# Encoder layer with attention: where VectorE scales a head's two halves by the reciprocal row sums

### What is the reference?

```
def one_block(qblk):
    s = einsum('bqkgd,bskd->bkgqs', qblk, k) * scale
    p = softmax(s, axis=-1)
    return einsum('bkgqs,bskd->bqkgd', p, v)
...
pool_out = pool_mixer(u, pool_w, pool_scale)
attn_out = block_attention(q, k, v)
mix = concatenate([pool_out, attn_out], axis=-1) @ w_out
x = x + rms_norm(mix, ln_mix_post)
```

### Which lines change?

`o_scale` of an even half head (the first half of a head) is called four steps later, at `u` 7 of the next head in place of `u` 3. That of an odd half head is called two steps later, at `u` 1 of the head after the next in place of `u` 7 of the next. In the last step both halves of head 14 are scaled. Nothing else is edited: all transfers, sums and waits stay in their places in the other engines' lists.

```
                 if s % 4 == 0 and s >= 4:
                     row_scales(s // 4 - 1)
-                if s % 4 == 3 and s >= 11:
-                    o_scale((s - 11) // 4)
+                if u == 7 and h >= 1:
+                    o_scale(2 * h - 2)
+                if u == 1 and h >= 2 or s == NSTEP - 1:
+                    o_scale(2 * h - 3 if u == 1 else 2 * h - 1)
```

### Where does the old version spend its time?

The page is one execution under the profiler, slowest core; times in us unless marked ns, Lnnn a source line. Parts: engine busy times, 40 slices in busy tenths (PEclk is TensorE's granted clock), DMA queues, the critical chain, the costliest instruction groups (busy, mean ns, idle before and its releaser), DMA issues.

```text
span 2371.2 us, 29645 instructions
## 1 busy us (share of the span) xinstructions
PE 2305.7 (97%) x10928; PEld 1907.5 (80%) x10928; DVE 1684.8 (71%) x1754; ACT 1038.1 (44%) x1539; POOL 951.7 (40%) x557
## 2 busy tenths in 40 slices
PE   8999999999999989999999999899999999999999
PEld 7888787877778868888887888788788888877877
DVE  5766788888755687676766555888889965575852
ACT  4433788888744453333333222444343333233221
POOL 0000345555423655444443566344456534550210
PEclk9999999999999999999999999999999999999999
DMA  5222233232268884453547867564457587676432
GB/s 198 72 73 97 87 59 74 61 54 59 49 159 246 246 252 161 138 173 122 171 141 262 305 254 263 163 219 163 155 199 260 196 325 265 249 244 236 147 120 75
DMA packets 333550, 402.75 MB, mean 170 GB/s; under 512 B 32736, under 2 KB 236512, under 8 KB 333280
## 3 DMA queue, kind: packets, MB, share of 16 engines
q1 hardware_dynamic: 333408, 400.87, 51.9%
HBM read 259.18 MB, written 137.43 MB: 167 GB/s over the span
## 4 chain that ended last, share of the span: by engine, by line
PE 80%; DVE 8%; DMA 5%; issue 3%; ACT 2%; POOL 1%; SPq 1%; POOLq 0%; DVEq 0%; ACTq 0%
PE ps L1424 46%; PE ps L1213 29%; PE ps L1216 5%; DMA row_scales<-recip 2%; DVE ring L2179 1%; DVE reg L2187 1%; DMA scales<-row_scales 1%; DMA xb<-x_turned 1%; DVE negmax L2083 1%; DMA f_turned<-ev 1%; DVE atb L2097 0%; DVE pt L2125 0%; DVE fhi L2299 0%; DMA ff_forms<-fhi 0%; ACT pt L1529 0%
## 5 line engine op out<-in xcount | busy, mean ns | idle before, releaser
L1424 PE MATMUL ps<-reg,ring 128*128 128x512 f32 x5544 | 1271.0, 391 | 27.0 <-DVE ring L2179 17.7
L1424 PEld LDWEIGHTS ps<-reg,ring 128*128 128x128 f32 x5544 | 1045.5, 189 | 251.2 <-DVE ring L2179 22.0
L1529 ACT ACTIVATE ring<-wraw 128x1024 fp32r<-128x1024 f32 (+2 forms) x152 | 143.7, 946 | 389.5 <-PE ps L1424 389.5
L2179 DVE TENSOR_TENSOR ring<-wraw,ring 128x1024 fp32r<-128x1024 f32 (+2 forms) x152 | 232.2, 1528 | 63.4 <-ACT ring L1529 62.6
L1213 PE MATMUL ps<-win,ht 128*128 128x512 f32 (+1 forms) x1152 | 228.2, 359 | 8.5 <-DVE win L2053 8.3
L1213 PEld LDWEIGHTS ps<-win,ht 128*128 128x128 f32 x1152 | 191.1, 191 | 39.3 <-DVE ht L2010 7.3
L1529 ACT ACTIVATE ring<-ws 128x1024 fp32r<-128x1024 f32 (+2 forms) x114 | 108.0, 947 | 253.3 <-PE ps L1424 236.3
L2179 DVE TENSOR_TENSOR ring<-ws,ring 128x1024 fp32r<-128x1024 f32 (+2 forms) x114 | 175.0, 1535 | 43.2 <-ACT ring L1529 42.6
L2125 DVE TENSOR_TENSOR pt<-ps,pt 128x512 fp32r<-128x512 f32 x256 | 173.6, 685 | 40.5 <-ACT pt L1529 37.6
L1213 PE MATMUL ps<-wout,ct 128*128 128x512 f32 x768 | 180.6, 393 | 2.0 <-DVE wout L2106 1.7
L1529 ACT ACTIVATE pt<-ps 128x512 fp32r<-128x512 f32 x256 | 153.3, 600 | 56.7 <-PE ps L1216 55.9
(11 more groups left out here) (205 smaller groups left out, 2921.4 us busy)
## 6 DMA issues: line engine op xcount, KB each, us to landing
reg<-ff_forms SPq DMA_DIRECT2D x42, 1536.0 KB, 10.0
ff_forms<-fhi SPq DMA_DIRECT2D x88, 512.0 KB, 3.2
wraw<-in_w_gate SPq DMA_DIRECT2D x88, 256.0 KB, 4.2
wraw<-in_w_up SPq DMA_DIRECT2D x88, 256.0 KB, 4.7
ff_forms<-ev SPq DMA_DIRECT2D x44, 512.0 KB, 2.9
wraw<-in_w_down SPq DMA_DIRECT2D x48, 384.0 KB, 5.4
reg<-ff_forms SPq DMA_DIRECT2D x14, 1024.0 KB, 6.8
xt_a<-in_xt SPq DMA_DIRECT2D x16, 512.0 KB, 4.5
```

What stands on the lines that cost most here:

```text
L1424: last = nc.tensor.matmul(ps[:, 2 * chain + m, :], ring[:, st % 3, a, m, k * P:(k + 1) * P], reg[:, k, i, e, :], start=OPENS[i] and k == 0 ...
L1529: copy = lambda out, src, **k: nc.scalar.activation(out, src, ACT.Copy, **k)
L2179: V.tensor_tensor(ring_block(u, st, 1), weight_source(u, i), f(ring_block(u, st, 0)), ALU.subtract).then_inc(S["w_split"], 1)
```

### How fast was the old version?

| | |
|---|---|
| time, median of 3 runs | 2365.9 us (2364.44 to 2367.6) |
| span of the profiled execution | 2371.2 us |
| TensorE matmul busy | 2305.7 us, 97% |
| VectorE busy | 1684.8 us, 71% |
| VectorE and ScalarE busy in 420 to 520 us, of 100 | 89.91 and 83.78 us |
| TensorE busy in the same 100 us | 97.06 us |
| GpSimd's wait for `crossed` before its sums | 176.2 us in 30 waits |
| TensorE granted clock, mean | 0.993 |

### What was expected?

TensorE was taken to bound the attention stage, VectorE close behind. Stalls of 49 us, some more for large loads and the stage's end, less 5 given back, made 50 us: 2416 us predicted, range 2375 to 2445.

### What happened to the run time?

New time over old: 1.0286, so slower.

| | before | changed |
|---|---|---|
| median of 4 runs | 2365.39 us | 2433.77 us (2427.93 to 2440.7) |
| ratio to before, 95% interval | | 1.0286 [1.0268, 1.0304] |
| span of the profiled execution | 2371.2 us | 2431.7 us |
| TensorE matmul busy, 10,928 matmuls each | 2305.7 us | 2330.1 us |
| first to last copy of `ot` (half heads 0 to 31) | 372.8 us | 433.5 us |

The kernel is 2.9% slower: the medians lie 68.4 us apart. The two profiled executions lie 60.5 us apart, since the one of the kernel before (2371.2 us) is longer than that kernel's median. In them the copies of `ot`, one for each half head, spread over 60.7 us more; the time ahead of the first copy and behind the last differs by 0.3 and 0.5 us. So the loss lies in the attention stage.

A forecast was written before the change was run, and what follows sets the result against it.

The forecast's parts named there:

- gates SyncE's list: Attention stage: the even product at u 7 lets the reciprocals' store out at about 449.1 us instead of 439.2.
- `crossed` queues behind the store: SyncE's list: crossed lands behind the reciprocals' store, near 461.5 us with the sum's end; copy at u 3 3.5 to 4 us late.
- strongest way to the other side: Crossed doesn't queue, lands at 456 us despite later issue; only the u 3 gain is left, 2361 us; chance of faster 0.10.
- The stall: ScalarE stalls at the copy of ot at u 3, TensorE behind it: 14 heads at 3.5 us, 49 us.
- large loads and the stage's end: Attention stage: some more stall where a large load stands in SyncE's list and at the stage's end, no size given.
- The gain of 3 to 6 us from the freed step at `u` 3: TensorE's wait at u 3: up to 0.4 us back in 15 heads, less the product's cost at u 1.

### Why was the prediction right?

The prediction was that the kernel gets some 50 us slower, because the later product also holds back a slow transfer that others queue behind. It came out 2.9% slower, 2433.77 us beside 2365.39: 68.4 us, inside the range but some 18 us above the 50.

**The main cause.** VectorE's product scales the half head `atb`, and SyncE issues the attention stage's transfers from one list, in which everything behind the store of `atb` waits for that product. The even product, that of a head's first half, at step `u` 7 of the next head instead of `u` 3 moved the store of 512 single reciprocals from 8.9 us ahead of the store of `atb` to 1.2 us behind it. That store takes 9.8 us to land in the median (7.8 to 13.4 us). `crossed`, the transfer that brings the other part of a half head to GpSimd's sum, goes out 0.7 us behind it and lands late. The sum is late, and ScalarE's copy of `ot`, the next half head, waits for the sum: 63.9 us in 21 waits where it had been 3.2 us. That the long store is the cause is shown: with the same 512 values stored in 128 pieces of 16 bytes and nothing else altered, the changed kernel took 2361.81 us beside 2361.88 of the kernel before, and ScalarE's wait was 7.3 us. The kernel before took 2356.6 us with that same short store, so all of the loss but some 5 us goes with the long store. The Trainium skill, "DMA: Bandwidth & Descriptors", section "Rules for kernel authors", says that a last dimension that isn't contiguous becomes one descriptor for each element; the trace agrees, with 384 packets under 512 bytes fewer for each store once it has 128 pieces and not 512.

**It is the list and not the product's place on VectorE.** The step of the prediction that the product "gates SyncE's list" held. With the odd product alone at its new place the kernel took 2366.78 us; with the same VectorE list and SyncE's list held until `u` 7 it took 2397.61 us. And with the short store in both, two heads in the middle of the stage take 47.22 us with the products at the old places and 47.21 us at the new ones.

**`crossed` queues behind the store.** The prediction rested on this, and its strongest way to the other side was that `crossed` has a wait of its own that no store makes. That fell: with `crossed` issued ahead of the store the kernel took 2384.16 us, two thirds of the loss back, and ScalarE's wait fell from 63.9 to 19.3 us. The Trainium skill, "DMA: Bandwidth & Descriptors", section "Queues, rings and completion order", says that each DMA engine takes descriptors in ring order and that a semaphore's increment lands only after all earlier writes of that engine. A transfer behind the long store agrees with it (in the changed kernel 8.9 us from the issue of `crossed` to the sum).

The order of issue is not all of it. With the long store moved up, out at `u` 4 as before the change, the kernel still took 2397.49 us. In that kernel and in the one with `crossed` ahead of the store there are eight heads in which a 512 KB load goes out 0.7 us ahead of `crossed` and the long store 0.6 to 1.1 us behind it. GpSimd's sum began 9.1 to 12.3 us after `crossed` in five of them and 4.8 to 5.5 us after it in the other three. With the short store, issued between the load and `crossed`, it began 4.3 to 5.2 us after. So a long store issued behind `crossed` seems able to hold it up, but does not do so each time; what decides is not shown.

**Terms of the sum that were off.** The stall was put at 3.5 us in each of 14 heads at `u` 3, 49 us, plus something for large loads and the stage's end. Measured, ScalarE waited for the sum 38.6 us in 12 such steps, 3.2 us each: this term was sized about right. Four things stood beside it:

- ScalarE also waited 13.6 us in 8 steps with `u` 7, which the sum left out. There the next store and `crossed` are listed behind the load of `scales` that waits for the long store to land; SyncE stood at this load for 60.9 us of the stage, 34.3 us before the change. That this is the way to these waits was not tested by itself.
- The gain of 3 to 6 us from the freed step at `u` 3 did not come. With the short store in both kernels the products at their new places give nothing back over two heads (47.21 us beside 47.22), and over the stage without its last copy the new places took 358.3 us beside 355.5.
- A second wait was not foreseen. The `scales` (reciprocals read back) of the odd half head are issued behind the even product and wanted two steps later; VectorE could begin only 9.3 us after one of these loads was issued, with the long store 0.6 us behind it. That was the longest case (the median landing is 3.7 us), and VectorE's waits for `scales` went from 13.8 to 28.3 us in all.
- The end of the stage was mentioned without a number. The last copy of `ot` waits 11.6 us for the sum, 3.2 us before the change, and comes 15.3 us after the one before it, 6.9 us before: 8.4 us.

What stays open: how the stall of 60.7 us over the copies of `ot` divides between the sum's and `scales`' waits, since one hides the other in a head; how much of the 31 us between the kernel with its list held until `u` 7 (2397.61 us) and the changed kernel is the 1.9 us by which that hold ends sooner; and why a long store issued behind `crossed` holds it up in some heads and not in others.

### What carries over to other kernels?

When an operation is moved on an engine with slack, look up who waits for its semaphore: a queue that issues in program order turns one late product into a late start of every transfer listed behind it. A small transfer can be the longest thing in such a queue; 2 KB in 4-byte pieces took 9.8 us here and 2 KB in 16-byte pieces 3.3 us, so read a transfer's time to landing, not its size. Two mends were measured: longer pieces for that transfer (in that run the values came in another order and the heads got other scales, so whoever reads them would have to be fitted), and what others wait for issued ahead of it, which gave two thirds of the loss back.

### What did the runs show of the hardware?

TensorE was busy 24.4 us longer (2330.1 against 2305.7) with the same matmuls. Part of that is its clock, which fell behind a stall. The changed kernel in four stretches (start and end in us, length, busy time of TensorE, its weight loads, VectorE, ScalarE and GpSimd with instructions, then the granted clock):

```profile
640.00:647.00 7.00, 6.18 (x38) 5.04 (x39) 5.22 (x8) 6.05 (x13) 0.96 (x1) 1.00 0.25 57
647.00:653.00 6.00, 1.49 (x10) 0.99 (x8) 2.67 (x4) 1.42 (x2) 0.90 (x1) 1.00 0.09 22
653.00:657.00 4.00, 4.00 (x17) 3.48 (x17) 2.35 (x4) 2.49 (x6) 3.37 (x4) 0.57 0.39 101
657.00:661.00 4.00, 4.00 (x25) 3.37 (x24) 2.89 (x5) 3.16 (x6) 3.27 (x5) 1.00 0.13 31
```

TensorE worked 1.49 us of the 6 us up to 653 and then ran 4 us at a mean of 0.57 of full speed, for most of it at 1.2 GHz; four matmuls of the product with the values took 1.92 us there and 1.17 us at full clock. The Trainium skill, "TensorE: Matmul & The Clock Gate", Part 1, says that this clock gate has just two levels, 1.2 and 2.4 GHz, and that activity releases the lower one; the rows agree, with a mean between the two behind the stall and 1.00 after it. So a stall of a few us is paid again, in part, once work goes on.

The other surprise is the one told above. In one head 12.3 us passed from the issue of `crossed` to GpSimd's sum, with a 512 KB load 0.7 us ahead and a store of 2 KB in 4-byte pieces 0.6 us behind. Two heads later the same three transfers with the same gaps took 4.8 us.
